# Projection: the fourth group of a tile's products laid between the head transposes of the preceding tile

## What was changed

`main` of the pipeline becomes `head` (groups 0 to 2 of the next tile's products) and `tail`, and `finish` becomes `stack` (head transposes) and `pool`. The fourth group of tile n + 1 is issued by `turn_stack` of tile n, in five pieces behind its second to sixth group of transposes. The transposes of x for tile n + 2 now come behind the head transposes of tile n, on all engines. ScalarE scales the fourth group behind its evacuations of the head transposes. The number and the shapes of the instructions stay the same.

```diff
             def call(stage, n, u, i):
-                stages[stage](n, u, TS if isinstance(n, int) and n == NB else P, i)
-
-            def pair(i):
-                for u in range(2):
-                    call(0, 2 * i + u + 1, 1 - u, i + u)
-                    call(1, 2 * i + u, u, i)
-                    call(2, 2 * i + u + 2, u, i + 1)
-                    call(3, 2 * i + u, u, i)
-                    call(4, 2 * i + u + 2, u, i + 1)
...
+                stage(n, u, TS if isinstance(n, int) and n == NB else P, i)
+
+            def step(n, u, i):
+                call(head, n + 1, 1 - u, i + u)
+                call(prepare, n, u, i)
+                call(stack, n, u, i)
+                call(tail, n + 1, 1 - u, i + u)
+                if not (isinstance(n, int) and n + 2 > NB):
+                    call(turn, n + 2, u, i + 1)
+                call(pool, n, u, i)
+                if not (isinstance(n, int) and n + 2 > NB):
+                    call(root, n + 2, u, i + 1)
...
-                for g, (a, b) in enumerate(GROUPS):
-                    act.wait_ge(product, 4 * n + g + 1)
-                    act.activation(pr[0:T, u, a:b], ps_g[0:T, g, 0:b - a], ACT.Identity, scale=rs[0:T, u:u + 1]).then_inc(product_read, 1)
+                for g in range(LAST):
+                    scale_group(n, u, T, g)
...
+            def scale_last(n, u, T, i):
+
+                scale_group(n, u, T, LAST)
...
-            pipeline(main=scale, turn=turn, finish=place, root=square, weights=split_weights, loop=act.Fori)
+            pipeline(head=scale, stack=place, tail=scale_last, turn=turn, pool=place_pool, root=square, weights=split_weights, loop=act.Fori)
...
+            def product_head(n, u, T, i):
+                for g in range(LAST):
+                    product_of(n, T, g, range(KC))
+                if isinstance(n, int) and n == 0:
+                    product_of(n, T, LAST, range(KC))
...
                     for s in range(min(4, NSLOT - 4 * g)):
                         ins = pe.transpose(ps_t[:, g % 2, P * s:P * s + T], stack[0:T, 4 * g + s, :].bitcast(F32), ident[0:T, 0:T])
                     ins.then_inc(turned, 1)
+                    if g >= 1 and T == P:
+                        following = TS if isinstance(n, int) and n + 1 == NB else P
+                        product_of(n + 1, following, LAST, (range(0, 2), range(2, 4), range(4, 6), range(6, 7), range(7, 8))[g - 1])
+
+            def turn_pool(n, u, T, i):
...
-            pipeline(main=product_of, turn=turn, finish=turn_stack, loop=pe.Fori)
+            pipeline(head=product_head, stack=turn_stack, turn=turn, pool=turn_pool, loop=pe.Fori)
...
-            pipeline(prepare=prepare, turn=turn, finish=place, root=rms, weights=split_weights, loop=dve.Fori, steps=st)
+            pipeline(prepare=prepare, stack=place, turn=turn, pool=place_pool, root=rms, weights=split_weights, loop=dve.Fori, steps=st)
```

More of the change, by code:

```diff
@@ L336, in phase_project, with pipeline @@
         N_T = 8
-        def pipeline(main=None, prepare=None, turn=None, finish=None, root=None, weights=None, loop=None, steps=None):
-            stages = [s or (lambda *_: None) for s in (main, prepare, turn, finish, root)]
+        LAST = len(GROUPS) - 1
+        def pipeline(head=None, prepare=None, stack=None, tail=None, turn=None, pool=None, root=None, weights=None, loop=None, steps=None):
+            none = lambda *_: None
+            head, prepare, stack, tail, turn, pool, root = (s or none for s in (head, prepare, stack, tail, turn, pool, root))
             def call(stage, n, u, i):
-                stages[stage](n, u, TS if isinstance(n, int) and n == NB else P, i)
-            def pair(i):
-                for u in range(2):
-                    call(0, 2 * i + u + 1, 1 - u, i + u)
-                    call(1, 2 * i + u, u, i)
-                    call(2, 2 * i + u + 2, u, i + 1)
-                    call(3, 2 * i + u, u, i)
-                    call(4, 2 * i + u + 2, u, i + 1)
-            call(2, 0, 0, 0)
+                stage(n, u, TS if isinstance(n, int) and n == NB else P, i)
[9 more added lines that the diff above has]
+                    call(root, n + 2, u, i + 1)
+            call(turn, 0, 0, 0)
             if weights:
                 weights()
[L358 to L361, removed]
+            call(root, 0, 0, 0)
+            call(head, 0, 0, 0)
+            call(tail, 0, 0, 0)
+            call(turn, 1, 1, 0)
+            call(root, 1, 1, 0)
             start = steps.done if steps else 0
-            pair(0)
+            for u in range(2):
+                step(u, u, 0)
             per_pair = steps.done - start if steps else 0
@@ L367, in pipeline @@
                     steps.done = start + i * per_pair
-                pair(i)
+                for u in range(2):
+                    step(2 * i + u, u, i)
             if steps:
                 steps.done = start + (NB // 2 - 1) * per_pair
[L371 to L382, removed]
+            step(NB - 2, 0, NB // 2 - 1)
+            step(NB - 1, 1, NB // 2 - 1)
+            call(prepare, NB, 0, NB // 2)
+            call(stack, NB, 0, NB // 2)
+            call(pool, NB, 0, NB // 2)
         def xrows(name_p, name_s, pattern, n, T):
@@ L458, in _ @@
             load_rope(1, 1, P)
-            pipeline(main=load_next, prepare=store_rows, finish=store_turned, loop=sp.Fori)
+            pipeline(head=load_next, prepare=store_rows, pool=store_turned, loop=sp.Fori)
             sp.wait_ge(stored[0], 16 * STORES * (NB // 2 + 1))
@@ L496, in scale, with scale_group @@
                     act.wait_ge(old_ready, n)
-                for g, (a, b) in enumerate(GROUPS):
-                    act.wait_ge(product, 4 * n + g + 1)
-                    act.activation(pr[0:T, u, a:b], ps_g[0:T, g, 0:b - a], ACT.Identity, scale=rs[0:T, u:u + 1]).then_inc(product_read, 1)
+                for g in range(LAST):
+                    scale_group(n, u, T, g)
+            def scale_group(n, u, T, g):
+                a, b = GROUPS[g]
+                act.wait_ge(product, 4 * n + g + 1)
+                act.activation(pr[0:T, u, a:b], ps_g[0:T, g, 0:b - a], ACT.Identity, scale=rs[0:T, u:u + 1]).then_inc(product_read, 1)
+            def scale_last(n, u, T, i):
+                scale_group(n, u, T, LAST)
             def place(n, u, T, i):
@@ L507, in place, with place_pool @@
                     act.activation(sT[:, 4 * g:4 * g + 4, 0:T], src, ACT.Copy).then_inc(read_act, 1)
+            def place_pool(n, u, T, i):
                 act.wait_ge(turned, N_T * n + 7)
                 act.activation(zT[:, :, 0:T], ps_t[:, 0, 0:256].rearrange("p (s n) -> p s n", n=P)[:, :, 0:T], ACT.Copy).then_inc(read_act, 1)
-            pipeline(main=scale, turn=turn, finish=place, root=square, weights=split_weights, loop=act.Fori)
+            pipeline(head=scale, stack=place, tail=scale_last, turn=turn, pool=place_pool, root=square, weights=split_weights, loop=act.Fori)
         @block.tensor
@@ L520, in turn, with product_of @@
                 ins.then_inc(xt, 1)
-            def product_of(n, u, T, i):
-                pe.wait_ge(x_lo, n + 1)
-                for g, (a, b) in enumerate(GROUPS):
+            def product_of(n, T, g, chunks):
+                a, b = GROUPS[g]
+                if chunks[0] == 0:
+                    if g == 0:
+                        pe.wait_ge(x_lo, n + 1)
                     if not (isinstance(n, int) and n == 0):
                         pe.wait_ge(product_read, 4 * (n - 1) + g + 1)
[L527 to L531, removed]
-                    ins.then_inc(product, 1)
+                for c in chunks:
+                    if isinstance(n, int) and n == 0 and g == 0:
+                        pe.wait_ge(w_lo, c + 1)
+                    for k, (p, q) in enumerate(((xhi, whi), (xhi, wlo), (xlo, whi))):
+                        ins = pe.matmul(ps_g[0:T, g, 0:b - a], p[:, c, 0:T], q[:, c, a:b], start=(c == 0 and k == 0), stop=(c == KC - 1 and k == 2))
+                if chunks[-1] == KC - 1:
+                    ins.then_inc(product, 1)
+            def product_head(n, u, T, i):
[3 more added lines that the diff above has]
+                    product_of(n, T, LAST, range(KC))
             def turn_stack(n, u, T, i):
@@ L645, in place, with place_pool @@
                     dve.tensor_copy(sT[:, 4 * g:4 * g + k, 0:T], src[:, 0:k, :]).then_inc(read_dve, 1)
+            def place_pool(n, u, T, i):
+                src = ps_t[:, 1, :].rearrange("p (s n) -> p s n", n=P)[:, :, 0:T]
                 dve.wait_ge(turned, N_T * n + 8)
```

## The computation

```python
def project(x, pos, lw):
    B, T, _ = x.shape
    n = rms_norm(x, lw['norm1'])
    proj = n @ lw['w_in']                     # 1024 -> 1576 columns
    u, q, k, v, qi, ki, wi, qm = jnp.split(proj, cuts, axis=-1)
    q = partial_rope(rms_norm(q.reshape(B, T, N_HEADS, HEAD_DIM), lw['q_norm']), pos, ROT_DIM)
    k = partial_rope(rms_norm(k.reshape(B, T, N_KV_HEADS, HEAD_DIM), lw['k_norm']), pos, ROT_DIM)
    qi = partial_rope(qi.reshape(B, T, IDX_HEADS, IDX_DIM), pos, IDX_ROT_DIM) * (IDX_DIM ** -0.5)
    ki = partial_rope(ki.reshape(B, T, 1, IDX_DIM), pos, IDX_ROT_DIM)[:, :, 0]
    qm = rms_norm(qm.reshape(B, T, MEM_HEADS, HEAD_DIM), lw['mem_q_norm'])
    ...
# pool_mixer(u, ...): windowed means of u less u, a linear map for each group, a scale
# then sparse attention, memory attention, output projection, gated feed-forward
```

## Where the time went without the edit

| what | value |
|---|---|
| median of 3 runs | 3710.62 us (3704.87 to 3719.12) |
| the profiled execution, its span | 3702.1 us |
| TensorE matmul busy | 3263.2 us (88%) |
| VectorE busy | 2260.1 us (61%) |
| ScalarE busy | 1078.5 us (29%) |
| from one tile's x evacuation to that ten tiles later (208.24 to 482.01 us) | 273.77 us |

### One profiled run, no edit

One profiled execution on the slowest core, in us unless ns is written; L12 is line 12 of the kernel. 1 busy time (PEld: TensorE's weight loads), 2 busy tenths in 40 slices (PEclk: granted clock), 3 DMA queues, 4 the chain that ended last, 5 costly groups with the idle time before them and its releaser, 6 DMA issues. The chain is left out here.

```text
span 3702.1 us, 51508 instructions
## 1 busy us (share of the span) xinstructions
PE 3263.2 (88%) x19482; PEld 2934.2 (79%) x19482; DVE 2260.1 (61%) x4788; ACT 1078.5 (29%) x1854; POOL 785.9 (21%) x404
## 2 busy tenths in 40 slices
PE   3999985787888887888789999999979899999997
PEld 2777764566666665667689999999969899999997
DVE  5667672777777766684226656656531666666654
ACT  2222222455455544444212221221221211211221
POOL 0000002111000000000245433433214434434420
PEclk7999996999999998999889999999989899999999
DMA  4122225221111010000321111111132211111101
GB/s 138 63 93 84 76 86 151 55 55 33 49 28 28 28 28 25 14 15 13 114 86 35 57 45 34 57 45 34 33 113 75 69 35 45 57 34 45 57 11 48
DMA packets 164909, 202.67 MB, mean 55 GB/s; under 512 B 27775, under 2 KB 138660, under 8 KB 162596
## 3 DMA queue, kind: packets, MB, share of 16 engines
q1 hardware_dynamic: 164772, 200.90, 17.2%
HBM read 155.61 MB, written 45.25 MB: 54 GB/s over the span
## 5 line engine op out<-in xcount | busy, mean ns | idle before, releaser
L1642 DVE SCALAR_TENSOR_TENSOR ffn_gv<-ffn_up,ffn_taps,ffn_gv 128x1056 f32<-128x1056 f32 (+2 forms) x264 | 418.5, 1599 | 157.0 <-ACT ffn_gv L1595 150.6
L1663 DVE TENSOR_TENSOR feed_hT<-feed_hT,ffn_ps_d 128x352 f32<-128x352 f32 x528 | 275.3, 522 | 329.1 <-PE ffn_ps_d L1548 329.1
L1535 PE MATMUL ffn_ps_u<-feed_nhi,feed_up_hi 128*128 128x352 f32 x2112 | 459.7, 326 | 15.8 <-DVE feed_nlo L1673 11.0
L1535 PE MATMUL ffn_ps_u<-feed_nhi,feed_up_lo 128*128 128x352 f32 x2112 | 456.6, 324 | 0.0
L1535 PE MATMUL ffn_ps_u<-feed_nlo,feed_up_hi 128*128 128x352 f32 x2112 | 456.2, 324 | 0.0
L1535 PEld LDWEIGHTS ffn_ps_u<-feed_nhi,feed_up_hi 128*128 128x128 f32 x2112 | 360.9, 190 | 19.3 <-DVE feed_nlo L1673 12.4
L1548 PE MATMUL ffn_ps_d<-ffn_a_hi,ffn_down_hi 128*128 128x352 f32 x1056 | 343.9, 326 | 29.3 <-DVE ffn_a_lo L1654 24.0
L1535 PEld LDWEIGHTS ffn_ps_u<-feed_nhi,feed_up_lo 128*128 128x128 f32 x2112 | 363.8, 188 | 0.0
L1535 PEld LDWEIGHTS ffn_ps_u<-feed_nlo,feed_up_hi 128*128 128x128 f32 x2112 | 360.2, 188 | 0.0
L862 POOL TENSOR_SCALAR att_diag<-ident,keep_w 128x128 f32<-128x128 f32 (+1 forms) x136 | 79.6, 606 | 1310.7 <-PE att_ps_s L892 800.6
L1548 PE MATMUL ffn_ps_d<-ffn_a_lo,ffn_down_hi 128*128 128x352 f32 x1056 | 343.0, 325 | 0.0
(11 more groups left out here) (258 smaller groups left out, 5964.5 us busy)
## 6 DMA issues: line engine op xcount, KB each, us to landing
feed_raw_up<-in_w_up SPq DMA_DIRECT2D x44, 1024.0 KB, 4.9
scratch_sT<-proj_sT SPq DMA_DIRECT2D x16, 1472.0 KB, 5.2
ffn_raw_down<-in_w_down SPq DMA_DIRECT2D x22, 1024.0 KB, 4.9
feed_nlo<-scratch_mixT SPq DMA_DIRECT2D x16, 528.0 KB, 7.7
proj_x<-in_x_prompt SPq DMA_DIRECT2D x16, 512.0 KB, 4.7
att_qi<-scratch_sT SPq DMA_DIRECT2D x16, 512.0 KB, 3.6
att_qa<-scratch_sT SPq DMA_DIRECT2D x16, 512.0 KB, 5.2
att_qb<-scratch_sT SPq DMA_DIRECT2D x32, 256.0 KB, 5.8
```

Of the source, the lines that this page charges most:

```text
L1535: ins = pe.matmul(ps_u[:, half, s, 0:SUB], a[:, q, k, :], b[:, k, SUB * s:SUB * s + SUB], start=(k == 0 and n == 0), stop=(k == KC - 1 and ...
L1642: ins = dve.scalar_tensor_tensor(gv[:, half, lo:hi], up[:, lo + shift + j - 2:hi + shift + j - 2], taps[:, 2 * j + half, e:e + 1], gv[:, h ...
L1663: dve.tensor_tensor(at, at, ps_d[:, j % 2, 0:SUB], ALU.add).then_inc(partial_read[j % 2], 1)
```

## Expected

The prediction took TensorE's new wait for VectorE's preparation to offset the filled gaps in the projection: about 27.7 us a tile, 0.4 more than before, 6 us over sixteen tiles, giving 3717 us, range 3702 to 3736.

## On the chip

Slower: a run takes 0.61% more time than it did.

The changed kernel takes 3735.24 us (median of 4 runs, 3733.06 to 3739.85) against 3711.36 us for the kernel before: a ratio of 1.0061, with a 95% interval of 1.0049 to 1.0074. It is 23.9 us slower. The profiled execution took 3733.5 us, its span is 3731.7 us.

What follows compares the result with a forecast made beforehand.

Steps and rivals of the forecast that it cites:

- VectorE's preparation: Projection, ahead of the head transposes: TensorE is through at 368.61 us and waits 3.00 us for VectorE's last split at 371.61.
- x transposes cover no wait any more: Projection, TensorE: the x transposes, now behind the head transposes, no longer cover a wait and count 0.87 us a tile.
- The sum per tile: One projection tile: 14.54 + 3.00 + 5.33 + 0.87 + 3.87 = 27.61 us, with hand-offs about 27.7, 0.4 more than before.
- 6.20 had been summed: Stage behind the wait: 5.33 us for 23 head transposes and the fourth group's products, then 0.87 for the x transposes.
- a rival at about 3800 us: Projection: half clock for the 5.33 us behind each wait, kernel about 3800 us; no chance of its own given.
- No measurable change: Whole kernel: 6 us more over sixteen tiles, 3717 us; within 0.5% was given a chance of 0.80.
- slower by over 0.5%: Whole kernel: the outcome of a slowdown beyond 0.5%, given a chance of 0.13.
- filling the gaps between the head transposes: Projection, TensorE's waits for ScalarE and VectorE to empty two banks: alone saves at most some 1.9 us a tile, 30 over sixteen.

## Afterwards

### Why the prediction held in its direction and missed in size

The main cause of the measured 23.9 us: the change takes 2.83 us of TensorE's work a tile, the fourth group of products, out of a stretch in which it ran beside VectorE, and puts it behind VectorE's end, where it makes the path longer. TensorE now stands idle for 2.91 and 3.35 us in turn in front of the head transposes. With the new order of the stages but the fourth group left where it was, the kernel took 3710.7 us, as before. In the projection's 24.8 us, about 13 are that longer path, and about 12 are TensorE's clock, which falls behind that wait in every second tile.

- The prediction had VectorE's preparation set the start of the head transposes, and TensorE wait 3.0 us for it. The trace shows that: 2.91 and 3.35 us. With VectorE's row norm (2.7 us) moved into its own gap and TensorE's instructions untouched, the kernel went from 3735.2 to 3703.9 us. The Trainium skill, page "Perfetto Trace Analysis", section "Optimization Strategies", says that when the matmul engine waits for other engines, those are to be made faster; this run agrees, with 31 us.
- It had the x transposes cover no wait any more and add 0.87 us to the path. With TensorE's x transposes alone put back ahead of the head transposes, a tile at full clock took 27.03 instead of 27.90 us: 0.87.
- The sum per tile, 0.4 us more than before, is the step that failed. At full clock the two tiles of a pair (the loop's body holds two) are longer by 0.59 (27.90 against 27.31) and by 0.95 us (28.43, measured with idle work in the wait that keeps the clock up, against 27.48), 0.77 on average or 12 us over sixteen tiles, where 6 were forecast. The chain of VectorE was read from one tile only; in the other the loop turns and it takes 17.81 instead of 17.27 us. In the kernel before, that chain ended at 399.48 us and TensorE got to the head transposes at 399.79, so it held nobody up. And the head transposes with the fourth group and the x transposes took 6.40 us, where 6.20 had been summed. The difference lies at the ends: the first six products took 0.79 us instead of 0.71, and the eight x transposes up to the pooling 0.97 instead of 0.87.
- The clock was left out of the sum and named as a rival at about 3800 us, half clock behind every wait. It came in part: half clock behind the wait in the second tile of each pair, 1.56 us a time. With 1.74 us of idle transposes put into the wait, the kernel took 3723.7 us instead of 3735.2, so the idle time was what brought the clock down there; from the first tile's pooled sums to the sixteenth's it then took 419.87 instead of 431.72 us. Those 11.85 us, a seventh of the rival's price, are nearly as large as the rest of the loss.
- "No measurable change" therefore fails: with the sum doubled and the clock added, 6 us became 24, 0.6% and clear of the scatter. The outcome is the one that had been given a chance of 0.13, slower by over 0.5%. That 3735.24 us still lies inside the range, 0.8 us below its end, is luck: the sum had no term of that size.
- That filling the gaps between the head transposes was worth up to 1.9 us a tile was too much in its turn. With the new order alone, and the fourth group left where it was, the gaps were 0.25 and 0.15 us: the order had closed most of them by itself, most likely because ScalarE and VectorE now empty the head transposes before they deal with x (no run separates this from the later scaling of the fourth group). The order alone saves about 0.8 us a tile at full clock, and falls of the clock among the first products take most of that back. What was left for the fourth group was its cost: at full clock a tile in which the loop turns took 26.70 us with the order alone and 28.43 with the laying between, 1.73 us more.

What stays open is when exactly the clock falls. It fell behind waits of 3.35 us and not behind 2.91 us in the changed kernel. With the x transposes ahead it fell behind 2.47 us, and behind 2.03 us in one tile but not behind 2.04 in another. With the order alone it fell among the first products with no wait longer than 0.6 us shown before it, while the kernel before, with waits of up to 0.8 us, kept 1.00 up to the sixteenth tile. The length of the last wait alone doesn't tell, and no run separates what does. Also open is whether the laying between pays anywhere: no run moves VectorE's row norm with the fourth group left among the products, so it isn't shown how much of the 3703.9 us is owed to the laying.

### What to carry to other kernels

Before work is moved into an engine's gaps, see beside whom it ran: taken out of a stretch that another engine needs anyway, it leaves a wait there, and what it fills elsewhere must be worth more than that. Read the chain of the other engine in every tile of the loop's body, since a turn that is hidden now comes to the surface once it sets the pace. Price the clock as a term of the sum when a change gathers small gaps into one long one; idle work in the wait, which costs no path, shows what it is worth (11.6 us here), and a shorter chain on the engine waited for was the larger remedy (31 us).

### What the runs showed of the hardware

- TensorE's granted clock went from 1.00 to 0.50 (from 2.4 to 1.2 GHz) behind an idle stretch of 3.35 us, and was back at 1.00 some 4 us later; meanwhile products of 256 columns followed each other at 0.21 us instead of 0.12. The Trainium skill, page "TensorE: Matmul & The Clock Gate", section "Why this matters for your kernels", warns that a longer idle gap between bursts of matmuls takes the clock back to half; this trace agrees. It also fell without one: with the order alone, in 11 of 12 tiles, no wait was longer than 0.6 us.
- More work on an engine made the kernel faster: 16 transposes that nobody reads, 1.74 us a tile, saved 11.6 us.
- Half clock cost time only where TensorE set the pace. Behind the wait it cost 1.56 us a time; among the first products, with slack ahead of VectorE, a tile of 28.44 us with 0.94 as mean clock was as long as one of 28.43 with 1.00. With the order alone, where that slack was 0.49 us, a tile of the same kind took 27.42 us with a fall instead of 26.70.
